# A decoder step on eight cores: eleven weight blocks get homes of their own, and some blocks change the engine that prepares them

### What is the reference?

```python
def decoder_layer(x, p_l, ..., is_prompt):
    z = rms_norm(x, W['g_mix'][l]) @ W['w_in'][l]
    ...                                     # conv, retention, latent attention
    all_ckv = jnp.concatenate([past_ckv, c_kv], axis=1)      # the cached keys
    km, vm = mla_keys_values(all_ckv, all_kpe, W['w_uk'][l], W['w_uv'][l], W['g_kn'][l])
    om = attend(qm, km, vm, pos, k_pos)
    x = x + (g_a * y_a + g_b * y_b + g_c * y_c) @ W['w_out'][l]
    hf = rms_norm(x, W['g_ffn'][l])
    x = x + (jax.nn.silu(hf @ W['w_gate'][l]) * (hf @ W['w_up'][l])) @ W['w_down'][l]
    pg = jax.nn.sigmoid(rms_norm(x, W['g_ple'][l]) @ W['w_ple_gate'][l])
    x = x + pg * (p_l @ W['w_ple_proj'][l])
```

### What was edited?

Eleven more raw buffers are laid over memory whose former contents are dead once the products of layer two's own attention are done (`early_homes`). The first eleven ffn_in blocks of layer two are loaded into them, in one go, after SyncE has waited for the last users of that memory; the last of these waits is `at_o`. The other blocks keep the ring of eight and turn in it without those eleven; `SLOT` gives a block's buffer, `FORMER` the block that held it before. In ffn_out the pattern of preparation goes from PDPDPDPDPDP to PDWPDWPDWPD per group: P from 6 to 4, D from 5 to 4, W from 0 to 3. Two semaphores of the softmax become one.

```diff
-KINDS = {0: ("PPP",), 1: ("P",), 2: ("PP",), 4: ("PWPP",), FT // 2: ("PDPDPDPDPDP",)}
+KINDS = {0: ("PPP",), 1: ("P",), 2: ("PP",), 4: ("PWPP",), FT // 2: ("PDWPDWPDWPD",)}
...
 RAW, HIGH = 8, 5
+EARLY = 11
+EARLY0 = B0[LAST]["ffn_in"]
+SLOT = [n % RAW if n < EARLY0 else RAW + n - EARLY0 if n < EARLY0 + EARLY else (n - EARLY) % RAW for n in range(NBLK)]
+FORMER = [max([m for m in range(n) if SLOT[m] == SLOT[n]], default=None) for n in range(NBLK)]
+TURN_OF_SLOT = [SLOT[:n + 1].count(SLOT[n]) for n in range(NBLK)]
...
+        early_homes = [names["v_nat"][0], names["v_nat"][0] + 4096, off_mix, names["h_hi"][0] + 12 * D, off_s + 8 * T * 4, off_s + 8 * T * 4 + 4096,
+                       names["zt"][0], off_g, off_g + 4096, off_qk, names["uk"][0]]
+        w_raw += [at_offset(f"w_raw{RAW + i}", 8 * P, a) for i, a in enumerate(early_homes)]
...
+        def block_loaded(eng, n):
+            if SLOT[n] >= RAW:
+                eng.wait_ge(early_loaded.s, EARLY * DMA)
+            else:
+                eng.wait_ge(w_loaded[SLOT[n]].s, TURN_OF_SLOT[n] * DMA)
...
                 for n in range(loaded[0], n_end):
-                    if n >= RAW:
-                        sp.wait_ge(w_begun.s, n - RAW + 2)
-                    sp.dma_start(w_raw[n % RAW][:, :], stream[n]).then_inc(w_loaded[n % RAW].s, DMA)
+                    if SLOT[n] >= RAW:
+                        continue
+                    if FORMER[n] is not None:
+                        sp.wait_ge(w_begun.s, FORMER[n] + 2)
+                    sp.dma_start(w_raw[SLOT[n]][:, :], stream[n]).then_inc(w_loaded[SLOT[n]].s, DMA)
...
                 sp.dma_start(ret_sample_out[l].rearrange("h d e -> d h e"), state_n[:, :, :]).then_inc(st_stored.s, DMA)
+                load_to(B["ret_out"] + 8)
+
+                sp.wait_ge(gn_y.s, gn_y.at(l, 1))
+                sp.wait_ge(ret_st.s, ret_st.at(l, 1))
+                sp.wait_ge(st_stored.s, st_stored.at(l, DMA))
+                sp.wait_ge(ret_stored.s, ret_stored.at(l, DMA))
+                sp.wait_ge(at_s.s, at_s.at(l, 4))
+                sp.wait_ge(n_turned.s, TURN["at"])
+                sp.wait_ge(uk_low.s, uk_low.at(l, 1))
+                sp.wait_ge(at_o.s, at_o.at(l, 1))
+                for n in range(EARLY0, EARLY0 + EARLY):
+                    sp.dma_start(w_raw[SLOT[n]][:, :], stream[n]).then_inc(early_loaded.s, DMA)
                 load_to(NBLK)
...
                 def cut_at(b):
 
                     n = cuts[0]
-                    while n < NBLK and n - RAW + 2 <= b and (n not in SPLIT_NO or SPLIT_NO[n] < HIGH or SPLIT_BLOCKS[SPLIT_NO[n] - HIGH] + 2 <= b):
+                    while n < NBLK and (FORMER[n] is None or FORMER[n] + 2 <= b) and (n not in SPLIT_NO or SPLIT_NO[n] < HIGH or SPLIT_BLOCKS[SPLIT_NO[n] - HIGH] + 2 <= b):
                         n += 1
                     cut_to(n)
```

More of the change, by code:

```diff
@@ L236, in build @@
         end = o
+        early_homes = [names["v_nat"][0], names["v_nat"][0] + 4096, off_mix, names["h_hi"][0] + 12 * D, off_s + 8 * T * 4, off_s + 8 * T * 4 + 4096,
+                       names["zt"][0], off_g, off_g + 4096, off_qk, names["uk"][0]]
+        assert len(early_homes) == EARLY
+        w_raw += [at_offset(f"w_raw{RAW + i}", 8 * P, a) for i, a in enumerate(early_homes)]
+        w_lo += [at_offset(f"w_lo{RAW + i}", 8 * P, a, F32R) for i, a in enumerate(early_homes)]
         k_smp = at_offset("k_smp", 512, off_s + 4 * T * 4, F32, [512])
@@ L352, in build @@
         w_loaded = [Sem(f"w_loaded{r}") for r in range(RAW)]
+        early_loaded = Sem("early_loaded")
         w_split = Sem("w_split")
@@ L476, in build @@
         t_root = Sem("t_root")
-        t_mx = Sem("t_mx")
+        t_top = Sem("t_top", 2)
         t_mt = Sem("t_mt")
-        t_dg = Sem("t_dg")
         t_bc = Sem("t_bc")
@@ L643, in _ @@
                 for half in (slice(0, G), slice(G, 2 * G)):
-                    ins = pool.tensor_tensor(w_lo[n % RAW][:, half], w_raw[n % RAW][:, half], w_hi[SPLIT_NO[n] % HIGH][:, half].bitcast(F32), ALU.subtract)
+                    ins = pool.tensor_tensor(w_lo[SLOT[n]][:, half], w_raw[SLOT[n]][:, half], w_hi[SPLIT_NO[n] % HIGH][:, half].bitcast(F32), ALU.subtract)
                 ins.then_inc(w_split.s, 1)
@@ L679, in chunk @@
                         wait_k(k)
-                    hi, lo = w_hi[SPLIT_NO[n] % HIGH], w_lo[n % RAW]
+                    hi, lo = w_hi[SPLIT_NO[n] % HIGH], w_lo[SLOT[n]]
                     first, last = three(out, (hi[:, a:a + M], lo[:, a:a + M]),
@@ L1072, in sample_softmax @@
                 if step == 0:
-                    pe.wait_ge(t_mx.s, t_mx.at(l, 1))
+                    pe.wait_ge(t_top.s, t_top.at(l, 1))
                     pe.transpose(bank[7][0:HM, KVL:KVL + P], small[:, 0:8], ident).then_inc(t_mt.s, 1)
                 elif step == 1:
-                    pe.wait_ge(t_dg.s, t_dg.at(l, 1))
+                    pe.wait_ge(t_top.s, t_top.at(l, 2))
                     mm(bank[7][:, 392:392 + HM], ones[0:HM, :], small[0:HM, 16:24], start=True, stop=True).then_inc(t_bc.s, 1)
@@ L1141, in block_products @@
                     else:
-                        pe.wait_ge(w_loaded[n % RAW].s, (n // RAW + 1) * DMA)
+                        block_loaded(pe, n)
                     for s in range(2):
@@ L1145, in block_products @@
                         if n in SPLIT_NO:
-                            w = (w_hi[SPLIT_NO[n] % HIGH][:, cols], w_lo[n % RAW][:, cols])
+                            w = (w_hi[SPLIT_NO[n] % HIGH][:, cols], w_lo[SLOT[n]][:, cols])
                             a, ins = halves_product(out, w, st, k + s, rows, first and s == 0, last and s == 1)
                         else:
-                            a = ins = mm(out[0:rows, :], st.whole(k + s, rows), w_raw[n % RAW][:, cols], start=False, stop=False)
+                            a = ins = mm(out[0:rows, :], st.whole(k + s, rows), w_raw[SLOT[n]][:, cols], start=False, stop=False)
                         if s == 0:
@@ L1466, in cut_to @@
                         act.wait_ge(w_begun.s, SPLIT_BLOCKS[q - HIGH] + 2)
-                    act.wait_ge(w_loaded[n % RAW].s, (n // RAW + 1) * DMA)
-                    copy(w_hi[q % HIGH][:, :], w_raw[n % RAW][:, :]).then_inc(w_high.s, 1)
+                    block_loaded(act, n)
+                    copy(w_hi[q % HIGH][:, :], w_raw[SLOT[n]][:, :]).then_inc(w_high.s, 1)
                 cuts[0] = max(cuts[0], min(n_end, NBLK))
@@ L2594, in sample_softmax @@
                     settled()
-                    v.tensor_reduce(small[:, 0:8], sc[:, :, :].rearrange("p t h -> p h t"), AX.X, ALU.max).then_inc(t_mx.s, 1)
+                    v.tensor_reduce(small[:, 0:8], sc[:, :, :].rearrange("p t h -> p h t"), AX.X, ALU.max).then_inc(t_top.s, 1)
                 elif step == 2:
@@ L2599, in sample_softmax @@
                     settled()
-                    v.tensor_scalar(small[0:HM, 16:24], ident[0:HM, 0:HM], small[0:HM, 8:9], None, ALU.mult).then_inc(t_dg.s, 1)
+                    v.tensor_scalar(small[0:HM, 16:24], ident[0:HM, 0:HM], small[0:HM, 8:9], None, ALU.mult).then_inc(t_top.s, 1)
                 elif step == 3:
@@ L2641, in lows_at @@
                         v.wait_ge(w_high.s, SPLIT_NO[n] + 1)
-                        tt(w_lo[n % RAW][:, :], w_raw[n % RAW][:, :], w_hi[SPLIT_NO[n] % HIGH][:, :].bitcast(F32), ALU.subtract).then_inc(w_low.s, 1)
+                        tt(w_lo[SLOT[n]][:, :], w_raw[SLOT[n]][:, :], w_hi[SPLIT_NO[n] % HIGH][:, :].bitcast(F32), ALU.subtract).then_inc(w_low.s, 1)
                         lows[0] += 1
```

### What does the profiler show before the change?

How to read it: one execution, slowest core, us unless ns; L and a number is a source line. 1 busy time by engine, 2 the same in 40 slices (tenths; PEclk the granted TensorE clock), 3 DMA queues, 4 the chain that set the end, 5 groups by cost and what they waited for, 6 DMA issues and landing times.

```text
span 1105.0 us, 16421 instructions; the slowest of 8 cores (1085.6 to 1105.0 us)
## 1 busy us (share of the span) xinstructions
PE 970.0 (88%) x6237; PEld 793.4 (72%) x6237; DVE 549.2 (50%) x1037; ACT 591.4 (54%) x1096; POOL 743.6 (67%) x568
## 2 busy tenths in 40 slices
PE   3999999988989999999999987988786886699765
PEld 3999999976778899999999977764453673222232
DVE  3386385474744343332311269485466564245663
ACT  4547575557465555555544563556747352245564
POOL 4887559663312687877798666888968425567796
PEclk9999999989899988888899989988788898689998
DMA  8684446452101466555556635756657223599883
GB/s 274 192 248 136 130 139 200 154 181 77 58 20 58 138 190 226 157 169 167 160 187 182 236 118 141 226 185 221 197 191 245 71 83 114 171 271 314 290 273 113
DMA packets 56087, 190.66 MB, mean 173 GB/s; under 512 B 8390, under 2 KB 11782, under 8 KB 55496
## 3 DMA queue, kind: packets, MB, share of 16 engines
q1 hardware_dynamic: 52936, 183.00, 52.6%
q0 software_dynamic: 288, 4.72, 1.5%
q10 hardware_dynamic: 2784, 1.89, 0.5%
HBM read 186.51 MB, written 3.07 MB: 172 GB/s over the span
## 4 chain that ended last, share of the span: by engine, by line
PE 64%; DVE 14%; ACT 8%; DMA 6%; POOL 6%; issue 3%; SPq 0%; POOLq 0%; DVEq 0%; ACTq 0%
PE bank L656 15%; PE bank L657 15%; PE bank L658 15%; POOL w_lo L644 6%; DMA w_raw<-in_stream 5%; PE bank L1149 3%; ACT w_hi L1439 3%; PE bank L1134 2%; PE bank L1135 2%; PE bank L1083 1%; DVE x_sel L2698 1%; DMA pages<-in_pages 1%; PE bank L1030 1%; DVE zl L2652 1%; PE bank L1020 1%
## 5 line engine op out<-in xcount | busy, mean ns | idle before, releaser
L644 POOL TENSOR_TENSOR w_lo<-w_raw,w_hi 128x512 fp32r<-128x512 f32 x562 | 741.4, 1350 | 352.4 <-ACT w_hi L1439 352.2
L1439 ACT ACTIVATE w_hi<-w_raw 128x1024 fp32r<-128x1024 f32 x295 | 307.2, 1052 | 168.7 <-DMA w_raw<-in_stream 100.6
L656 PE MATMUL bank<-h_hi,w_hi 128*128 128x258 f32 x1032 | 309.3, 300 | 11.6 <-DVE qk L2715 6.3
L657 PE MATMUL bank<-h_lo,w_hi 128*128 128x258 f32 x1032 | 302.6, 293 | 0.0
L658 PE MATMUL bank<-h_hi,w_lo 128*128 128x258 f32 x1032 | 301.6, 292 | 0.0
L656 PEld LDWEIGHTS bank<-h_hi,w_hi 128*128 128x128 f32 x1032 | 208.4, 202 | 15.9 <-DVE qk L2715 6.9
L657 PEld LDWEIGHTS bank<-h_lo,w_hi 128*128 128x128 f32 x1032 | 209.5, 203 | 0.6
L658 PEld LDWEIGHTS bank<-h_hi,w_lo 128*128 128x128 f32 x1032 | 209.4, 203 | 0.0
L1134 PE MATMUL bank<-w_hi,h_halves 128*97 128x512 f32 (+1 forms) x113 | 55.1, 488 | 15.2 <-POOL w_lo L644 9.8
L1149 PE MATMUL bank<-w_raw,h_full 128*33 128x512 f32 (+1 forms) x124 | 60.6, 628 | 0.0
L1134 PEld LDWEIGHTS bank<-w_hi,h_halves 128*97 128x97 f32 (+1 forms) x113 | 21.7, 192 | 46.4 <-issue 17.8
(11 more groups left out here) (494 smaller groups left out, 1758.6 us busy)
## 6 DMA issues: line engine op xcount, KB each, us to landing
w_raw<-in_stream SPq DMA_DIRECT2D x331, 512.0 KB, 4.4
tab<-in_tab SPq DMA_DIRECT2D x1, 1734.0 KB, 19.6
xT<-in_x SPq DMA_DIRECT2D x1, 1032.0 KB, 6.4
uk<-in_uk SPq DMA_DIRECT2D x2, 512.0 KB, 10.0
uv<-in_uv SPq DMA_DIRECT2D x2, 512.0 KB, 12.0
out_ret_p<-ret_stage ACTq DMA_DIRECT2D x2, 512.0 KB, 5.5
uk_t<-in_ukt SPq DMA_DIRECT2D x2, 512.0 KB, 5.4
out_ckv_o<-ckvT ACTq DMA_DIRECT2D x2, 258.0 KB, 5.8
```

The costliest lines, as they stand in the source:

```text
L644: ins = pool.tensor_tensor(w_lo[n % RAW][:, half], w_raw[n % RAW][:, half], w_hi[SPLIT_NO[n] % HIGH][:, half].bitcast(F32), ALU.subtract)
L656: a = mm(out, w[0], rhs[0], start=first, stop=False)
L657: mm(out, w[0], rhs[1], start=False, stop=False)
L1439: return A(out, in_, ACT.Copy, **kw)
```

### What were the times without the change?

| | us |
|---|---|
| median of 3 executions | 1097.33 |
| lowest, highest | 1090.01, 1173.07 |
| the profiled execution: its own time | 1106.83 |
| its span (core 1; all cores 1085.6 to 1105.0) | 1105.0 |

### What was expected?

Weight loading was taken to bound layer two's feed-forward stage. 1105 + 18.5 (stall) - 2.5 (load wait) - 19 (return) = 1102 us in profile terms, 1094 us on the median, eight times in ten between 1075 and 1113 us.

### Did it help?

The kernel now needs 1.6% more time.

| | before | after |
|---|---|---|
| median, us | 1097.18 (4 runs) | 1110.39 (4 runs) |
| lowest, highest | 1090.01, 1173.07 | 1106.46, 1113.69 |
| ratio to before | | 1.0156 (95%: 1.009 to 1.0223) |
| the profiled execution: its own time, span | 1106.83, 1105.0 | 1108.23, 1106.4 |

The change costs about 1.6%.

The account below looks back on a forecast made before the run.

Parts of the forecast that it names:

- The stall: Before the cached keys: the first ple_proj block lands behind twelve blocks at 1.65 us, some 18 to 19 us on the path.
- The idle start of ffn_in: About 20 us into ffn_in nothing can be loaded, as the ring of eight stays full while early blocks are used.
- The return: Feed-forward stage of layer two: some 124 us against 143 us, 19 us less, as eleven blocks' loading leaves it.
- a load wait ahead of ffn_in: Before ffn_in, a further 2 to 3 us of load wait goes; the sum takes 2.5 us.
- The prediction's whole sum: Whole kernel: 1105 + 18.5 - 2.5 - 19 = 1102 us in the profile's terms, a change of -3 us.
- The letters: In ffn_out, four blocks fewer on GpSimd, 13 us, counted inside the feed-forward stage's sum, not beside it.
- The other side: If GpSimd and a low clock pace ffn_in and ffn_out, early blocks return almost nothing, the stall stands alone: 1120 us.

### Why was the prediction right about the cost and wrong about the return?

**The main cause.** The change takes 1.6% more time because one load stands in the wrong place. Right before the cached keys ScalarE, which works through its list in order, splits the first block of the ple_proj weights. The change issues that block's load behind the loads of the eleven early blocks, so it lands 23 us after the end of the layer's own attention (at_o) instead of 1.4 us, and all engines wait. From at_o to the first transposition of the cached keys 23.6 us pass, against 2.9 us before. With that one load issued ahead of the early ones the interval is 2.8 us and the kernel takes 1092.69 us, ratio to the old one 0.9966 (0.9921 to 1.0011) where the change has 1.0156 (1.009 to 1.0223). With the loads left as they are and ScalarE's split put off it is 0.8 us, and the ratio is 0.9942 (0.9872 to 1.0012). Either way the kernel is back at the time of the old one, within the noise.

**The stall.** The prediction said that the block's landing would move behind twelve blocks of 1.65 us each and that nothing would hide it: 18 to 19 us on the path. Right in its mechanism, and nearly in its size: 20.7 us. The Trainium skill, DMA: Bandwidth & Descriptors, section "Queues, rings and completion order", says that on each DMA engine descriptors are consumed in ring order. The trace agrees, the twelfth load landing 16.1 us after its own issue where it took 3.4 us without the eleven ahead of it.

**The idle start of ffn_in.** The prediction said that for some 20 us into ffn_in (the first part of the feed-forward block) nothing could be loaded, as the early blocks are used up while the ring of eight stays full. Right: on the slowest core ffn_in's first product came at 970.5 us, the next load went out at 991, and no block landed between 974.6 and 994.6 us.

**The return.** Here the prediction failed. It took the time from ffn_in to the end for the length of the weight stream: 20 us of rest, 91 us for 55 blocks and 13 us behind the last landing, 124 us against 143 us, so 19 us less; and it took off 2.5 us more for a load wait ahead of ffn_in. Measured are 9.8 us and 0.6 us. The failed step is to read a DMA share of 0.98 as the stage's only bound and to price what leaves it at 1.65 us a block. TensorE was close behind: one group of four blocks takes it 5.99 us without any wait, eleven of them 66 us, and with a slower first group (8.8 us on that core, partly at the low clock) and the work ahead of the first group and behind the last, an estimate of ffn_in without load waits comes to some 75 us. The trial bears it out. With seven eighths of the bytes taken from every block that is multiplied whole, ffn_in came to 75.4 us in the old kernel and to 75.5 us in the one with the ple_proj load put first, and TensorE was busy more than 19.7 of the 20 us from 970 to 990. So ffn_in had 9.5 us to give, and the early loads took 6.5 of them. The number was in view: from 1020 to 1040 us of the old profile, where the DMA share was read, TensorE was busy 17.30 of 20 us. In the sum's own terms the stream is what was mis-sized. On the slowest core of the changed kernel its three parts were 20.5, 101 and 14.4 us, 135.9 and not 124: the 55 loads ran from 991 to 1092 us, 1.8 us each and not 1.65, as loading slackened where ffn_out begins (223 GB/s from 1050 to 1060 us) and in the norm ahead of ple_gate (143 GB/s from 1080 to 1090), where SyncE waited for TensorE to use up blocks of the full ring (13.8 us in all from 1044 to 1060 us, 12.2 us from 1079 to 1092). The prediction's whole sum was -3 us and the stages add up to +11.3; of the 14.3 us between them 9.2 are this step, 2.2 the stall, 1.9 the load wait that did not go, and 1.0 the cached keys.

**The letters.** The change also takes four ffn_out blocks from GpSimd and two from VectorE, by new letters in the pattern of preparation, and TensorE multiplies all six whole. The prediction held their 13 us to be inside its sum, not beside it, and rightly did not add them. Alone, in the old kernel, the new letters are worth 2.2 us in ffn_out and a ratio of 0.9968 (0.9945 to 0.9992): the 38 us chain of GpSimd in the old profile hid the load stream, of which two waits, 6.5 and 8.2 us, then stand in the chain of one core. Each block that is multiplied whole costs TensorE 1.77 us against 1.1 us for a split one. The Trainium skill, FP8 and Floating Point Precision, section "TensorE Precision Notes", has true FP32 as four passes through the array. The trace agrees, 0.89 us for 512 columns being four times 0.22 us.

**The other side.** The prediction named a time of 1120 us for the case that the early blocks return almost nothing. Its own terms give less, 1097 + 18.5 = 1116 us. The measured 1110 us lies between that and the forecast: the stall stood, half of the return came.

**What stays open.** With the ple_proj load put first the stages add up to 9.6 us less than before, 0.9%, but the timed ratio is 0.9966 with an interval to 1.0011. With the split put off they add up to some 15.6 us less, 1.4%, and the ratio is 0.9942 with an interval to 1.0012. Whether either is worth more than the noise is not settled; nor was it tried to have both together.

### What carries over to other kernels?

Before loads are put early into a queue, look for the next one that somebody in order will wait for, and let it pass first: a prefetch of eleven blocks cost 21 us through one block behind it. A busy share near one names a bound, not the distance to the next; before pricing relief by the rate, take the busy time of the second engine in the same row, or take the bytes away in a trial and see where the stage stops. An engine whose instructions fill 38 us of the chain may hide another limit only 2 us behind it.

### What did the runs show of the hardware?

- Loading at 287 to 309 GB/s cost the matrix work beside it nothing that these runs can show: TensorE was busy 23.3 of 24 us, and the eight pairs of cached-key tiles took 54.2 to 57.0 us against 56.5 us without such loads.
- TensorE's clock where the cached keys begin, on the slowest core of each profile unless said. In the change TensorE had stood idle for 24 us (granted 0.57 on average from 851 to 877 us, and 0.50 in the last 10 us of that), and the first 18 products of the first pair then took 0.22 us each and the next ones 0.12. In the old kernel, after an idle time of 2.5 us, the granted clock read 1.00 from 866 to 870 us and 0.63 from 870 to 872, and the first nine products took 0.22 us. With the split put off (core 1) they took 0.12 us each from the first on, at granted clock 1.00, and the pairs were 3.3 us shorter than in the change. 0.22 and 0.12 us are the levels of 1.2 and 2.4 GHz. Eighteen products that take 0.1 us longer make 1.8 us, so by this estimate the clock there is about half of the 3.3 us. The Trainium skill, TensorE: Matmul & The Clock Gate, section "Wait — 56ns, not 53.3ns?", gives 426.7 ns from start to start at the low and 215.7 ns at the high clock for 512 columns. The trace agrees at the low level, with 0.43 us for a product of a split block, and is a little above it at the high one, with 0.23 to 0.24 us.
- SyncE took 7 us to issue eleven loads of 512 KB, 0.64 us each, so issuing them was not the limit at 1.65 us a block.
